# First weight unit on ScalarE's queue, and the first two blocks of x transposed and rounded ahead of it

**Trace summary.** One profiled execution on the slowest core, in us unless ns is written; L12 is line 12 of the kernel. 1 busy time (PEld: TensorE's weight loads), 2 busy tenths in 40 slices (PEclk: granted clock), 3 DMA queues, 4 the chain that ended last, 5 costly groups with the idle time before them and its releaser, 6 DMA issues.

```text
span 1088.8 us, 14568 instructions
## 1 busy us (share of the span) xinstructions
PE 1076.7 (99%) x5051; PEld 895.8 (82%) x5051; DVE 821.0 (75%) x1465; ACT 542.4 (50%) x759; POOL 16.0 (1%) x41
## 2 busy tenths in 40 slices
PE   8999999999999999999999999999999999999997
PEld 7898888888888888889888888888888878888886
DVE  5555566688877888888988777888889767778655
ACT  5664444555555555555556444454444444345442
POOL 0000000000000000000000000000000000000000
PEclk9999999999999999999999999999999999999999
DMA  8776666555655555647655545655554457655552
GB/s 282 200 221 194 193 193 193 174 182 178 199 175 174 175 173 178 206 158 230 202 168 193 171 158 193 211 176 155 188 178 156 158 208 255 232 194 191 196 194 110
DMA packets 113306, 205.84 MB, mean 189 GB/s; under 512 B 11180, under 2 KB 16872, under 8 KB 112872
## 3 DMA queue, kind: packets, MB, share of 16 engines
q1 hardware_dynamic: 113216, 205.21, 58.3%
q10 hardware_dynamic: 40, 0.01, 0.0%
HBM read 203.10 MB, written 2.10 MB: 188 GB/s over the span
## 4 chain that ended last, share of the span: by engine, by line
PE 91%; DVE 6%; ACT 1%; DMA 1%; issue 0%; SPq 0%; DVEq 0%; ACTq 0%
PE stream L1548 29%; PE stream L1550 28%; PE stream L1549 28%; DVE wlo L910 2%; PE stream L1704 1%; DVE mixed L901 1%; DMA mixed<-in_x 1%; DVE area L901 1%; ACT whi L578 1%; PE stream L1705 0%; PE mixer L1843 0%; PE mixer L1682 0%; PE mixer L1821 0%; PE mixer L1789 0%; PE mixer L1666 0%
## 5 line engine op out<-in xcount | busy, mean ns | idle before, releaser
L578 ACT ACTIVATE whi<-raw 128x1024 fp32r<-128x1024 f32 (+1 forms) x376 | 395.8, 1054 | 494.4 <-PE stream L1550 468.3
L910 DVE TENSOR_TENSOR wlo<-raw,whi 128x1024 fp32r<-128x1024 f32 (+1 forms) x376 | 456.5, 1217 | 229.7 <-ACT whi L578 226.2
L1548 PE MATMUL stream<-whi,xboth 128*128 128x512 f32 (+1 forms) x1240 | 485.4, 391 | 0.0
L1550 PE MATMUL stream<-whi,xboth 128*128 128x512 f32 (+1 forms) x1240 | 480.7, 388 | 0.0
L1549 PE MATMUL stream<-wlo,xboth 128*128 128x512 f32 (+1 forms) x1240 | 480.4, 387 | 0.0
L1548 PEld LDWEIGHTS stream<-whi,xboth 128*128 128x128 f32 x1240 | 232.8, 188 | 49.7 <-issue 4.0
L1550 PEld LDWEIGHTS stream<-whi,xboth 128*128 128x128 f32 x1240 | 232.8, 188 | 47.8
L1549 PEld LDWEIGHTS stream<-wlo,xboth 128*128 128x128 f32 x1240 | 233.0, 188 | 45.7
L1548 PE MATMUL stream<-whi,yhi 128*128 128x512 f32 x192 | 75.9, 395 | 1.5 <-DVE ylo L1385 1.5
L1549 PE MATMUL stream<-wlo,yhi 128*128 128x512 f32 x192 | 74.9, 390 | 0.0
L1550 PE MATMUL stream<-whi,ylo 128*128 128x512 f32 x192 | 74.8, 390 | 0.0
(11 more groups left out here) (250 smaller groups left out, 583.7 us busy)
## 6 DMA issues: line engine op xcount, KB each, us to landing
raw<-in_w_in SPq DMA_DIRECT2D x286, 512.0 KB, 3.4
raw<-in_w_branch SPq DMA_DIRECT2D x48, 512.0 KB, 4.6
raw<-in_w_out SPq DMA_DIRECT2D x32, 512.0 KB, 4.5
raw<-in_w_in SPq DMA_DIRECT2D x12, 256.0 KB, 3.3
area<-in_x SPq DMA_DIRECT2D x2, 1024.0 KB, 7.5
out<-area SPq DMA_DIRECT2D x8, 256.0 KB, 2.3
mixed<-in_x SPq DMA_DIRECT2D x3, 512.0 KB, 8.8
raw<-in_dsa_w_uv SPq DMA_DIRECT2D x4, 256.0 KB, 2.9
```

The lines of the kernel that those rows point to most:

```text
L578: nc.scalar.activation(whi[:, slot, :, 0:width], raw[:, slot, :, 0:width], ACT.Copy).then_inc(whi_ready, 1)
L910: nc.vector.tensor_tensor(wlo[:, slot, :, 0:width], raw[:, slot, :, 0:width], whi[:, slot, :, 0:width].bitcast(F32), ALU.subtract).then_in ...
L1548: nc.tensor.matmul(to, left_hi[:, kt, tokens], high, start=first, stop=False)
L1550: last = nc.tensor.matmul(to, left_lo[:, kt, tokens], high, start=False, stop=final)
```

**Timings so far.**

- median of 3 runs: 1089.39 us (1089.14 to 1089.51)
- profiled execution, its own time: 1090.55 us
- profiled execution, span: 1088.8 us
- granted TensorE clock: 0.998
- TensorE matmul busy: 1076.7 us, 99%
- VectorE busy: 821.0 us, 75%
- ScalarE busy: 542.4 us, 50%
- mean rate of the transfers: 189 GB/s

**Reference program.**

```python
D_MODEL, SEQ = 2048, 256
h = rmsnorm(x, pre_norm_g[l])                       # x: (1, 256, 2048) float32
proj = jnp.einsum('bsd,dn->bsn', h, w_in[l])        # all mixers' inputs and gates
...                                                 # three mixers, y_a, y_b, y_c
mixed = sum of g[:, :, b] * (y_b @ w_branch[l, b])
out = jnp.einsum('bsd,de->bse', mixed, w_out[l])
x = x + rmsnorm(out, post_norm_g[l])
```

**Change tried.** The two loads of weight unit 0 leave SyncE's queue and are issued by ScalarE, behind its load of the norm's weights. TensorE transposes blocks 0 and 1 of x, then does two dummy transposes (instead of six between block 0 and the products), then the products of both halves of unit 0. ScalarE and VectorE split a k tile of x ahead of the weight half that goes with it. The products of k tile 0 take the same order as those of the other k tiles: xlo by whi ahead of xhi by wlo.

```diff
--- before.py
+++ after.py
@@ -424,9 +424,7 @@
                                  ).then_inc(half_landed[u] if j == 0 else raw_landed[u % RING], 16)
 
             load_x(0)
-            load_first(0, (0,))
             load_x(1)
-            load_first(0, (1,))
             load_first(1, (0, 1))
             load_x(2)
             load_first(2)
@@ -586,6 +584,8 @@
                                          ).then_inc(banks_free, 1)
 
             nc.scalar.dma_start(rows_g[:, :], pre_norm_g[0].rearrange("(b d) -> b d", d=P)).then_inc(g_landed, 16)
+            for j, landed in enumerate((half_landed[0], raw_landed[0])):
+                nc.scalar.dma_start(raw[:, 0, j, :], w_in_d[:, j, COL_A:COL_A + GROUP]).then_inc(landed, 16)
             act.wait_ge(cols_turned, 1)
             nc.scalar.activation(cols[:, 40:56], M[0][:, 0:KT], ACT.Copy).then_inc(cols_ready, 1)
             act.wait_ge(cols_ready, 1)
@@ -599,11 +599,10 @@
                 nc.scalar.activation(whi[:, u, j, :], raw[:, u, j, :], ACT.Copy
                                      ).then_inc(whi_ready if j else half_whi, 1)
 
-            round_half(0, 0)
             for j in range(UNIT_KT):
                 act.wait_ge(x_turned, j + 1)
                 x_high(j)
-            round_half(0, 1)
+                round_half(0, j)
             for j in range(UNIT_KT):
                 act.wait_ge(x_turned, UNIT_KT + j + 1)
                 x_high(UNIT_KT + j)
@@ -937,10 +936,9 @@
                 nc.vector.tensor_tensor(wlo[:, u, j, :], raw[:, u, j, :], whi[:, u, j, :].bitcast(F32),
                                         ALU.subtract).then_inc(wlo_ready if j else half_wlo, 1)
 
-            split_half(0, 0)
             for j in range(UNIT_KT):
                 x_low(j)
-            split_half(0, 1)
+                split_half(0, j)
             for j in range(UNIT_KT):
                 x_low(UNIT_KT + j)
                 split_half(1, j)
@@ -1567,16 +1565,10 @@
                 pe.wait_ge(xhi_ready, kt + 1)
                 pe.wait_ge(whi_ready if j else half_whi, u + 1)
                 times(xhi, high)
-                if kt == 0:
-                    pe.wait_ge(half_wlo, 1)
-                    times(xhi, low)
-                    pe.wait_ge(xlo_ready, 1)
-                    last = times(xlo, high)
-                else:
-                    pe.wait_ge(xlo_ready, kt + 1)
-                    times(xlo, high)
-                    pe.wait_ge(wlo_ready if j else half_wlo, u + 1)
-                    last = times(xhi, low)
+                pe.wait_ge(xlo_ready, kt + 1)
+                times(xlo, high)
+                pe.wait_ge(wlo_ready if j else half_wlo, u + 1)
+                last = times(xhi, low)
                 if j == UNIT_KT - 1:
                     last.then_inc(units_done, 1)
 
@@ -1615,9 +1607,9 @@
                         last.then_inc(x_turned, 1)
 
             turn_x(0)
-            keep_busy(6)
+            turn_x(1)
+            keep_busy(2)
             multiply_early(0, 0)
-            turn_x(1)
             multiply_early(0, 1)
             turn_x(2)
             multiply_early(1, 0)
```

**After the run.** New time over old: 1.0013, so close to no change.

The changed kernel takes 1090.84 us in the median of 22 executions (1089.25 to 1093.19), the kernel before 1089.47 us (1088.67 to 1090.52) on the same chips: a ratio of 1.0013, 95% interval 1.0007 to 1.0019. So it is slower by 0.13%, and its times are spread over 3.9 us where before they were spread over 1.9 us. The executions that a profile was taken of stood the other way round: 1089.90 us after (span 1088.2 us), 1090.55 us before. What follows has to explain the spread as much as the median.

What follows compares the result with a forecast made beforehand. The prediction took TensorE as the limit over most of the span, its unbroken run beginning when x piece 2 lands. Earlier issue of that piece saved 0.5 us, all else zero: 1089.4 - 0.5 = 1088.9 us, range 1087.7 to 1090.4.

Steps and rivals of the forecast that it cites:

- The time is set by when TensorE's unbroken run begins: Over most of the span, TensorE limits; time saved in the opening is kept only if its unbroken run begins earlier.
- That run begins when x piece 2 lands: In the opening, TensorE finishes unit 0 at 9.91 us, then idles until x piece 2 releases the transposes at 11.42 us.
- The dropped dummies and the moved transposes only lengthen the idle stretch ahead of block 2 and are counted as zero: Before 9.91 us: four dummy transposes dropped (about 0.7 us) and four real ones moved forward, counted as zero.
- A lower clock after fewer dummies: Opening, smaller rival: fewer dummies and a longer pause give TensorE a lower clock for some microseconds; no separate chance given.
- Two issues fewer ahead of x piece 2 give back 0.5 us: SyncE's queue: x piece 2 issued near 2.8 instead of 3.74 us; half of the 0.94 us counted, 0.5 us.
- ScalarE's extra 0.9 us of issuing fits in its wait: ScalarE in the opening: 0.9 us more issuing fits in its 1.52 us wait ahead of the cols copy.
- The strongest way to the other side: Opening loads: earlier units 2 and 3 and a second queue land x piece 2 about 1 us later, giving 1090.4 us.
- within 0.2% of before: Whole kernel: time within 0.2% of the kernel before, chance 0.88; faster or slower by over 0.2%, 0.06 each.

**Why the prediction was wrong.**

The main cause first. x arrives by DMA in pieces, and TensorE transposes it in blocks: pieces 0, 1 and 2 bring blocks 0, 1 and 2. The change takes six dummy transposes out from between block 0 of x and TensorE's next work and puts a wait for x piece 1 there. TensorE then pauses from about 5.5 us on, for 1.46 and 0.83 us in two traces, just when its clock is due to rise from 1.2 to 2.4 GHz (at 5.5 to 6.2 us in the five traces in which it rose first). In the first trace the rise came before the pause (granted clock full from 5.51 us); in the second it came only at 9.65 us, and the first products ran at half speed, four in 2.06 us instead of 1.17 us. From the landing of x piece 1 to the regular stream of products it was 7.70 us in the first trace and 8.91 us in the second, so the late rise cost some 1.2 us. Filling the pause of the changed kernel with twelve dummies took 0.84 us off its mean (0.40 to 1.28), of 1.38 us that the change had added, and cut the spread of eleven executions from 2.9 to 1.5 us; taking the six dummies out of the kernel before, with nothing else changed, added 0.9 us (0.5 to 1.3). The Trainium skill, in TensorE: Matmul & The Clock Gate, section "What's actually happening", says that the array runs at 1.2 GHz when cold and at 2.4 GHz when warm, and that one kernel has a different number of slow matmuls from run to run; the traces agree, with the rise at 5.51 and 9.65 us in one and the same kernel.

Point by point:

- *The time is set by when TensorE's unbroken run begins.* Right in this form: the time less the start of the regular stream (the products of weight unit 2 on) is 1075.15 to 1075.25 us in all eight traces.
- *That run begins when x piece 2 lands.* Right for the kernel before, wrong for the changed one, and this is one of the two steps that failed. In the changed kernel TensorE waits for x piece 1 instead, and is unbroken from the transposes of block 1 on, at 7.02 us in one trace and 6.29 us in the other. It is done with weight unit 0 at 11.0 and 11.5 us, not by 9.9 us as the prediction had it, and block 2 is not waited for. So what happens at 6 to 10 us is on the path, and not free.
- *The dropped dummies and the moved transposes only lengthen the idle stretch ahead of block 2 and are counted as zero.* This is the step that failed in size: 0.8 to 0.9 us in the mean hung on the missing dummies, since a pause that opens there can put off the clock's rise. The idle stretch that was to take up everything ahead of it was read as 1.5 us from one trace. With the same loads in the same order, x piece 2 landed at 10.2 and 10.5 us in two other traces, not at 11.4 us, and TensorE in the kernel before was done with unit 0 at 9.9 us. The typical slack was thus 0.3 to 0.5 us, an estimate. The profiled execution's own time, 1090.55 us against a median of 1089.39 us, was the sign that it was a late one.
- *A lower clock after fewer dummies is a smaller rival, which the profile, at 1.00 throughout, does not suggest.* It was the main cause. The 1.00 in the opening means nothing, since the clock's record begins with its first full-speed stretch at 5.80 us. The timeline of the kernel before has the same four transposes of 128 columns at either speed, those of block 0 ahead of that point and those of block 1 behind it:

```profile
4.50 1.06 PE L1612 MATMUL mixer<-ident,mixed 128*128 128x128 f32 x4
...
7.62 0.60 PE L1612 MATMUL mixer<-ident,mixed 128*128 128x128 f32 x4
```

  A rise in the middle of the stretch that the change touches was there to be read.
- *Two issues fewer ahead of x piece 2 give back 0.5 us.* It is indeed issued at 2.81 instead of 3.74 us. In the four traces with unit 0 on ScalarE's queue it landed at 9.7 to 10.6 us, in the three with the loads as before at 10.2, 10.5 and 11.4 us. Whether it lands 0.5 us earlier is not settled by so few, but its landing no longer ends a wait, so the gain could not be kept.
- *ScalarE's extra 0.9 us of issuing fits in its wait.* Right: the copy of the norm's weights runs at 4.03 us, before at 4.12 us.
- *The strongest way to the other side*, x piece 2 landing 1 us later for the second queue, did not happen. Another effect of that queue did: unit 0's first half landed at 6.1 to 7.2 us in the four traces that have it there, and at 5.0 to 5.4 us in the three with one queue, though it is issued at 1.31 us in both. x piece 1 landed at 6.3 to 7.0 us against 5.6 to 6.6 us, though it is issued 0.5 us earlier. The Trainium skill, in DMA: Bandwidth & Descriptors, section "Issuing engines are not separate DMA queues", says that transfers issued by different engines run on the same 16 DMA engines and interleave; the trace of the changed kernel agrees: from 4 to 8 us 269 packets of ScalarE's queue went beside 572 of SyncE's.

That the time stayed within 0.2% of before, as the prediction thought most likely, speaks for how little is at stake in the opening, and not for its mechanism.

What is left is twofold. With the pause filled the changed kernel is still 0.44 us above before (0.12 to 0.76). The late landing of x piece 1 and unit 0 is a likely reason: the kernel before with unit 0's loads alone moved was 0.9 us slower in the mean (0.4 to 1.4), and 0.5 us without two of its eleven executions near 1091.9 us. It is argued, not shown: the new order with one queue and with its pause filled was not tried, and with unit 1's loads moved instead unit 0 was also late, at 6.3 us, and the mean only 0.3 us up. And the slowest executions are not traced. Of 33 executions of the changed kernel 14 lie above 1091 us, up to 1093.19, which stands for a run that starts after 15.8 us, while the latest start in any trace is 15.58 us. None of the eleven with the pause filled lies there, so the pause has to do with them; how late the clock rises in them, and what else they wait for, is open.

**What to carry to other kernels.**

Before moving or dropping work that computes nothing, look at when TensorE's clock rises, by the time of equal matmuls rather than by a mean share, and try keeping TensorE busy until it has risen; here a pause of 0.8 to 1.1 us ahead of the rise was followed by 3.4 to 4.0 us at half speed. A wait in one trace is slack only as far as that execution is typical: compare the profiled execution's own time with the median before counting on it. And putting the first loads on a second queue need not bring them sooner: here the first weights were issued at 1.31 us on either queue, and landed at 6.1 to 7.2 us on the second one instead of 5.0 to 5.4 us.

**What the runs showed of the hardware that was not expected.**

The moment of full clock was 5.5, 5.8, 5.8, 6.1 and 6.2 us in five traces and 9.7, 10.1 and 10.6 us in three, with nothing between; the three have a pause of 0.8 to 1.1 us (by TensorE's matmuls) that began near 5.5 us, before any rise. One trace of the changed kernel had a longer such pause, 1.46 us, and kept its clock, which had risen at 5.51 us. So in these eight traces a pause that began before the rise went with one about 4 us later, while pauses of 1.0 to 1.5 us after it, and 1.5 us at 9.9 us in the kernel before, left the clock at full speed.

One transfer, x piece 2, with all issues the same, took 7.6, 6.5 and 6.7 us from issue to landing in three traces.
